# A hybrid encoder layer on one core: six of eight modulation vectors computed between the blocks of the input projection

## The chip, the cores and the metric

The kernel runs on 1 core of one Trainium2 chip. The metric is the device time of one execution in microseconds (us).

## What is computed

An encoder layer works on two requests of 1024 and 256 tokens (1280 rows of 1024). From a conditioning vector `c` per request eight modulation vectors are computed; the first two enter the norm ahead of the projection, the other six are used much later (gates, second norm, final norm).

```python
mod = jnp.dot(jax.nn.silu(c), w_ada) + b_ada            # 6 vectors of 1024
sh1, sc1, g1, sh2, sc2, g2 = jnp.split(mod, 6, axis=-1)
h = rmsnorm(x, ln1_g) * (1 + sc1) + sh1
proj = jnp.dot(h, w_in)                                  # 1024 -> 2304 columns
...                                                      # attention, w_out, MoE
x = x + g1 * jnp.dot(o, w_out)
h2 = rmsnorm(x, ln2_g) * (1 + sc2) + sh2
x = x + g2 * hier_moe(h2, ...)
modf = jnp.dot(jax.nn.silu(c), w_adaf) + b_adaf          # 2 more vectors
return rmsnorm(x, lnf_g) * (1 + scf) + shf
```

## The kernel before

Each stage is a block in which every engine has its own list of instructions, tied by semaphores; a stage ends with a barrier of all engines.

`stage_modulation` computes all eight vectors. The transposed silu(c) (`cT`, two columns per 128 rows) is TensorE's stationary operand; the weights of `w_ada` and `w_adaf` stream past as 64 tiles of 128 x 1024 (8 per vector, 512 KB each) through `ring`, six tiles deep (L162, matmul L252: two halves of 512 columns per tile). VectorE adds the bias (L229) and for three vectors scales by a norm weight (L234); POOL stores each row to `mods` in DRAM (L193). In the same stage `w_in` is loaded in 16 half tiles (`wraw`, two deep, L153), one after every fourth modulation tile; ACT casts each to `w_hi` (L206), VectorE writes the rest to `w_lo` (L217).

`stage_projection` walks over 10 tiles of 128 tokens. For each, ACT squares x (L394), POOL takes the reciprocal root (L370), VectorE makes `h` with the two vectors (L437, L440), TensorE transposes it (L514), and ACT and VectorE split it in two (L398, L399, L444). Then TensorE does five blocks of columns (L530): blocks 0 to 3 of 512 and block 4 of 256 columns, 24 matmuls each, each block into a PSUM bank of its own. ACT copies a block out (L415, L413), VectorE applies rope (blocks 0 and 1) or a head norm and rope (blocks 3 and 4: reduce L471, POOL's root L382, L475 to L490), SP stores it. VectorE's list per tile t: `h` of tile t+1 first, then the blocks in turn, at block 2 the split of the next `h`. The last tile takes its blocks as 3, 4, 0, 1, 2.

The instructions of an engine run in the order written; nothing reorders them. SP's first transfers in the projection (x, the two vectors, the head-norm weights, rope rows) are issued only behind the barrier.

## Time and profile before

| | |
|---|---|
| Median of 3 runs | 1788.64 us (1784.96 to 1791.53) |
| The profiled execution's own time | 1788.42 us |
| its span in the profile | 1786.5 us |
| TensorE busy, share of the span | 88% |
| VectorE / ACT / POOL busy | 64% / 50% / 16% |
| First projection matmul | 138.59 us |
| Mean granted TensorE clock | 0.934 |

Times in the rows are counted from the span's start. Busy shares are means over stages with different limits, so a stage is read from its own window. A matmul's duration includes the part that overlaps its neighbours: the distance from start to start is its price. PEld is TensorE's weight load, which runs beside the matmuls. The granted clock is 1.00 at 2.4 GHz and 0.50 at 1.2 GHz. In brackets stands how long an engine was idle before an instruction, and what ended that.

### The profile page before, as it was taken

Reading aid. Unit: us, or ns where it says so; the run is one execution under the profiler, and the core shown is the slowest. Engines: PE = TensorE matmul, PEld = TensorE weight load, DVE = VectorE, ACT = ScalarE, POOL = GpSimd, SP = SyncE. Lnnn points to the kernel's source line nnn. Section 1 sums busy time; section 2 is a strip of 40 time slices with the busy share of each in tenths; the row PEclk is TensorE's granted clock in tenths of the full one; section 3 lists DMA queues with packets and bytes.
Section 4 is the critical chain, followed back from the end, with each engine's and each line's share of the span. In section 5 each row is a group of like instructions: output and inputs, shape, how many; then the busy total and the mean of one; then the engine's idle time right before and its main releaser. Section 6 shows DMA issues by size and latency. Waiting matters only on the chain. (4 is left out here: it accounts for less than half of the span.)

```text
span 1786.5 us, 24637 instructions
## 1 busy us (share of the span) xinstructions
PE 1574.8 (88%) x7910; PEld 1248.9 (70%) x7910; DVE 1140.3 (64%) x1793; ACT 892.8 (50%) x1334; POOL 290.4 (16%) x348
## 2 busy tenths in 40 slices
PE   9969999987899899987489952999999999999954
PEld 1117888877899777776368842788888888888731
DVE  2223344434566588885444446789898998989738
ACT  2111222215566566665222211787878787878721
POOL 0000111112111233332200001101111010100034
PEclk9988999997999899998689975999999999999977
DMA  9961122219711211110342354699999999999755
GB/s 384 395 240 46 65 80 87 69 55 336 190 37 29 61 37 42 49 54 30 132 152 109 112 191 182 211 399 410 405 404 406 404 400 406 407 405 403 272 207 228
DMA packets 154637, 381.02 MB, mean 213 GB/s; under 512 B 34460, under 2 KB 61340, under 8 KB 154564
## 3 DMA queue, kind: packets, MB, share of 16 engines
q1 hardware_dynamic: 141860, 335.88, 51.0%
q0 software_dynamic: 8096, 27.42, 4.1%
q10 hardware_dynamic: 4608, 16.78, 2.3%
q8 instruction: 41, 0.67, 0.2%
q14 instruction: 32, 0.26, 0.0%
HBM read 320.80 MB, written 59.24 MB: 213 GB/s over the span
## 5 line engine op out<-in xcount | busy, mean ns | idle before, releaser
L1960 DVE TENSOR_TENSOR exp_w_lo<-ring_raw,exp_w_hi 128x1024 fp32r<-128x1024 f32 x376 | 438.2, 1221 | 46.6 <-ACT exp_w_hi L1904 42.3
L1904 ACT CAST exp_w_hi<-ring_raw 128x1024 fp32r<-128x1024 f32 x376 | 368.1, 1051 | 52.5 <-PEq L93 30.4
L530 PE MATMUL prj_pp<-in_w_hi,prj_hT_hi 128*128 128x512 f32 (+1 forms) x400 | 149.5, 374 | 2.4 <-DVE prj_hT_lo L444 2.4
L530 PE MATMUL prj_pp<-in_w_lo,prj_hT_hi 128*128 128x512 f32 (+1 forms) x400 | 148.3, 371 | 0.0
L530 PE MATMUL prj_pp<-in_w_hi,prj_hT_lo 128*128 128x512 f32 (+1 forms) x400 | 148.2, 371 | 0.0
L1131 DVE CUSTOM_DVE_ANT_0 gqa_s<-gqa_sc,gqa_zero 128x1024 f32<-128x1024 f32 (+1 forms) x80 | 84.0, 1061 | 56.4 <-PE gqa_sc L1251 39.8
L1093 ACT CAST gqa_p_hi<-gqa_tp 128x512 fp32r<-128x512 f32 x136 | 73.6, 589 | 80.1 <-PE gqa_tp L1267 80.0
L252 PE MATMUL mod_pm<-mod_ring,mod_cT 128*2 128x512 f32 x256 | 111.5, 598 | 0.3 <-DVE mod_cT L211 0.3
L790 DVE CUSTOM_DVE_ANT_0 dil_s<-dil_sc,dil_counts 128x256 f32<-128x256 f32 x144 | 55.4, 422 | 83.2 <-PE dil_sc L870 75.3
L1874 POOL COPY exp_rows<-route_tokens 128x1 int32 (+1 forms) x32 | 35.7, 1116 | 438.9 <-PE exp_txp L2011 438.9
L2027 PE MATMUL exp_pa<-exp_w_hi,exp_xT_hi 128*128 128x512 f32 x256 | 104.8, 409 | 2.4 <-DVE exp_xT_lo L1964 2.4
L2027 PE MATMUL exp_pb<-exp_w_hi,exp_xT_hi 128*128 128x512 f32 x256 | 102.1, 399 | 3.8 <-DVE exp_w_lo L1960 3.8
L2027 PE MATMUL exp_pa<-exp_w_hi,exp_xT_lo 128*128 128x512 f32 x256 | 102.1, 399 | 0.0
L2027 PE MATMUL exp_pb<-exp_w_hi,exp_xT_lo 128*128 128x512 f32 x256 | 101.9, 398 | 0.0
L2027 PE MATMUL exp_pa<-exp_w_lo,exp_xT_hi 128*128 128x512 f32 x256 | 101.8, 398 | 0.0
L2027 PE MATMUL exp_pb<-exp_w_lo,exp_xT_hi 128*128 128x512 f32 x256 | 101.7, 397 | 0.0
L1141 DVE TENSOR_TENSOR gqa_p_lo<-gqa_tp,gqa_p_hi 128x512 fp32r<-128x512 f32 x136 | 87.3, 683 | 1.3 <-ACT gqa_p_hi L1093 1.2
L530 PEld LDWEIGHTS prj_pp<-in_w_hi,prj_hT_hi 128*128 128x128 f32 x400 | 76.2, 190 | 15.3 <-DVE prj_hT_lo L444 2.8
L2038 PE MATMUL exp_py<-exp_w_hi,exp_hT_hi 128*128 128x512 f32 x256 | 84.5, 411 | 2.1 <-DVE exp_hT_lo L1969 2.1
L530 PEld LDWEIGHTS prj_pp<-in_w_hi,prj_hT_lo 128*128 128x128 f32 x400 | 76.0, 190 | 13.0
L530 PEld LDWEIGHTS prj_pp<-in_w_lo,prj_hT_hi 128*128 128x128 f32 x400 | 76.2, 190 | 12.4
L252 PEld LDWEIGHTS mod_pm<-mod_ring,mod_cT 128*2 128x2 f32 x256 | 21.7, 85 | 89.3 <-issue 85.0
(317 smaller groups left out, 3505.7 us busy)
## 6 DMA issues: line engine op xcount, KB each, us to landing
ring_raw<-in_w SPq DMA_DIRECT2D x376, 512.0 KB, 6.0
mod_ring<-in_w_ada SPq DMA_DIRECT2D x48, 512.0 KB, 6.8
y<-exp_y ACTq DMA_DIRECT2D x32, 512.0 KB, 7.1
y<-dil_zeros SPq DMA_DIRECT2D x1, 9728.0 KB, 31.4
mod_wraw<-in_w_in SPq DMA_DIRECT2D x16, 576.0 KB, 7.2
mod_ring<-in_w_adaf SPq DMA_DIRECT2D x16, 512.0 KB, 6.0
prj_x<-in_x_all SPq DMA_DIRECT2D x10, 512.0 KB, 3.6
q<-prj_stage SPq DMA_DIRECT2D x20, 256.0 KB, 2.0
```

The costliest lines, as they stand in the source:

```text
L252: mm = pe.matmul(pm[v % 2][:, j * HALF:(j + 1) * HALF], cT[:, k, :], ring[:, n % NR, j * HALF:(j + 1) * HALF], start=(k == 0), stop=(k == ...
L530: mm = pe.matmul(pp[n][:, 0:hi - lo], a[:, b, k, :], w[:, k, lo:hi], start=(k == 0 and w is w_hi and a is hT_hi), stop=(k == KC - 1 and a ...
L790: step = dve.tensor_tensor_reduce(s[:, n % 2, x, :], sc[n % 2][:, x * WIN:(x + 1) * WIN], counts[:, table, :], -SCALE, 3e38, ALU.add, ALU. ...
L1093: act.copy(*halves(p_hi, u, hh, half)).then_inc(hi_kept[half], 1)
L1131: step = dve.tensor_tensor_reduce(s[:, n % 2, c], sc[n % 2][:, c], zero[:].to_broadcast([P, w]), -SCALE, 3e38, ALU.add, ALU.min, neg_max[: ...
L1141: dve.tensor_tensor(lo, src, hi.bitcast(F32), ALU.subtract).then_inc(lo_kept[half], 1)
L1874: pool.tensor_copy(rows[:, b:b + 1], tokens[:, bass.ds(e, 1)]).then_inc(rows_ready, 1)
L1904: act.copy(w_hi[:, to, :], src).then_inc(hi_done, 1)
L1960: dve.tensor_tensor(w_lo[:, to, :], raw_at(e, c)[0], w_hi[:, to, :].bitcast(F32), ALU.subtract).then_inc(lo_done, 1)
L2027: mm = pe.matmul(out[:], a[:, b, k, :], w[:, to, r * FE:(r + 1) * FE], start=(k == 0 and w is w_hi and a is xT_hi), stop=(k == KC - 1 and ...
L2038: mm = pe.matmul(py[:, half * HALF:(half + 1) * HALF], a[:, k, :], w[:, to, half * HALF:(half + 1) * HALF], start=(k == 0 and w is w_hi an ...
```

## The change

- The first stage computes two vectors only (16 tiles), through a ring of three. The 16 half tiles of `w_in` follow them (no longer between them), through a `wraw` of three. VectorE adds the two rows and scales the second ahead of all 16 subtractions.
- The first two tiles of x, the rope rows and the head-norm weights are loaded inside the first stage, behind `w_in`'s fourth load; the two vectors are read back from `mods` behind its fourteenth. Their buffers (`First`) and `cT` outlive the stage.
- The other six vectors are computed in the projection, in 48 slots, one behind each block. A slot is half of a part of 256 columns: four matmuls of 256 columns with a two-column stationary operand, all parts in one PSUM bank `pm`. SP loads a slot's 512 KB two slots ahead; VectorE adds a finished part to its bias (`take_row`), SP stores it.
- The loops over the first six tiles are written out; `stage` is packed more tightly.

```diff
-    NR, NW = 6, 2
+    NR, NW = 3, 3
...
+            for n in range(NWC):
                 k, half = divmod(n, 2)
                 if n >= NW:
                     sp.wait_ge(lo_ready, n - NW + 1)
                 sp.dma_start(wraw[:, n % NW, :], w_in.rearrange("(p k) n -> p k n", k=KC)[:, k, half * WHALF:(half + 1) * WHALF]
                              ).then_inc(raw_loaded[n % NW], 16)
+                if n == NW:
+                    first.load_tiles(sp, x_all, rope_tab, qn_g, kn_g)
+                if n == NWC - 3:
+                    sp.wait_ge(row_stored, 32)
+                    first.load_mods(sp, mods, 0)
...
+    CW, KS, NR, LAG = 256, 4, 2, 0
+        PARTS = [(v, part) for v in range(len(vectors)) for part in range(D // CW)]
+        NSLOT = len(PARTS) * KC // KS
...
         @block.sync
                 for n in order(last):
+                    slot = 5 * t + order(last).index(n) + NR
+                    if slot < NSLOT:
+                        load_ring(slot)
+                    slot -= NR + LAG
+                    if slot >= 2 and slot % 2 == 0 and slot <= NSLOT:
+                        store_row(slot // 2 - 1)
+                    if slot >= 2 and slot % 2 == 1 and slot // 2 + 1 < len(PARTS):
+                        load_bias(slot // 2 + 1)
...
         @block.vector
+            def take_row(i):
+                dve.wait_ge(ring_used, (i + 1) * KC // KS)
+                dve.wait_ge(bias_loaded[i % 2], 16 * (i // 2 + 1))
+                r = row[:, i % 2, :]
+                dve.tensor_tensor(r, r, pm[0:2, 0:CW], ALU.add).then_inc(row_ready, 1)
...
                 for n in order(last):
+                    slot = 5 * t + order(last).index(n)
+                    if slot and slot % (KC // KS) == 0 and slot <= NSLOT:
+                        take_row(slot * KS // KC - 1)
                     if n != 2:
                         (norm_b if n >= 3 else rope_a)(t, b, u, n, last)
...
         @block.tensor
+            def modulate(i):
+                if i >= NSLOT:
+                    return
+                part, c = divmod(i, KC // KS)
+                pe.wait_ge(ring_loaded[i % NR], 16 * (i // NR + 1))
+                if part and c == 0:
+                    pe.wait_ge(row_ready, part)
+                for k in range(KS):
+                    mm = pe.matmul(pm[0:2, 0:CW], cT[:, 2 * (c * KS + k):2 * (c * KS + k) + 2], ring[:, i % NR, k, :], start=(c + k == 0), stop=(c * KS + k == KC - 1))
+                mm.then_inc(ring_used, 1)
...
                     if n == 2 and not last:
                         transposes(t + 1)
+                    modulate(5 * t + order(last).index(n))
```

In the instruction lists below, brackets name the semaphores waited for, by the first name their number had in the program (so `mod_raw_loaded2` is `hT_ready` in the projection now). First SP's list at the program's start; before, down to the third of `w_in`'s loads:

```order
L146 DMA mod_c<-in_c_all 2x1024
L162 DMA mod_ring<-in_w_ada 128x1024
L153 DMA mod_wraw<-in_w_in 128x1152
L162 DMA mod_ring<-in_w_ada 128x1024 x4
L153 DMA mod_wraw<-in_w_in 128x1152
L162 DMA mod_ring<-in_w_ada 128x1024
L162 DMA mod_ring<-in_w_ada 128x1024 [waits mod_ring_used] x3
L153 DMA mod_wraw<-in_w_in 128x1152 [waits mod_lo_ready]
```

and now, the whole stage:

```order
L143 DMA mod_c<-in_c_all 2x1024
L149 DMA mod_ring<-in_w_ada 128x1024 x3
L149 DMA mod_ring<-in_w_ada 128x1024 [waits mod_ring_used] x13
L156 DMA mod_wraw<-in_w_in 128x1152 x3
L156 DMA mod_wraw<-in_w_in 128x1152 [waits mod_lo_ready]
L236 DMA in_x<-in_x_all 128x1024
L237 DMA in_rope<-in_rope_tab 128x160
L238 DMA in_gqk<-in_qn_g 128x64
L156 DMA mod_wraw<-in_w_in 128x1152 [waits mod_lo_ready] x10
L242 DMA in_sh<-mods 128x1024 [waits mod_row_stored]
L243 DMA in_a<-mods 128x1024
L156 DMA mod_wraw<-in_w_in 128x1152 [waits mod_lo_ready] x2
```

Eight loads stood ahead of the first wait, three do now, and the loads of `w_in` all stand behind the ring's. Second, TensorE's list around block 4 of a tile; before:

```order
L530 MATMUL prj_pp<-in_w_lo,prj_hT_hi 128x512
L530 MATMUL prj_pp<-in_w_hi,prj_hT_lo 128x512
L530 MATMUL prj_pp<-in_w_hi,prj_hT_hi 128x256 [waits prj_squared4]
L530 MATMUL prj_pp<-in_w_lo,prj_hT_hi 128x256
L530 MATMUL prj_pp<-in_w_hi,prj_hT_lo 128x256
```

and now, around block 4 of the first tile and into block 0 of the second:

```order
L581 MATMUL prj_pp<-in_w_hi,prj_hT_lo 128x512
L564 MATMUL prj_pm<-prj_ring,in_cT 2x256 [waits prj_ring_loaded1]
L564 MATMUL prj_pm<-prj_ring,in_cT 2x256 x3
L581 MATMUL prj_pp<-in_w_hi,prj_hT_hi 128x256 [waits prj_squared4]
L581 MATMUL prj_pp<-in_w_lo,prj_hT_hi 128x256
L581 MATMUL prj_pp<-in_w_hi,prj_hT_lo 128x256
L564 MATMUL prj_pm<-prj_ring,in_cT 2x256 [waits prj_row_ready,prj_ring_loaded0]
L564 MATMUL prj_pm<-prj_ring,in_cT 2x256 x3
L581 MATMUL prj_pp<-in_w_hi,prj_hT_hi 128x512 [waits mod_raw_loaded2,mod_row_ready]
```

A slot stands behind each block; the one behind block 4 here is an even slot and waits for `row_ready`. Third, VectorE's list at a tile's start; before:

```order
L486 TENSOR_TENSOR prj_sq<-prj_stage,prj_rope 128x4x16 x2
L490 TENSOR_TENSOR prj_stage<-prj_t,prj_sq 128x128 [waits mod_ring_loaded2]
L437 SCALAR_TENSOR_TENSOR prj_h<-prj_x,prj_rstd,prj_a 128x1024 [waits mod_silued,mod_cT_copied]
L440 TENSOR_TENSOR prj_h<-prj_h,prj_sh 128x1024 [waits mod_ring_used]
L457 TENSOR_TENSOR prj_t<-prj_stage,prj_rope 128x128 [waits mod_raw_loaded0,prj_staged4,prj_copied0]
```

and now, at the third tile's start and, as the last two rows, behind block 3's last operation of the first tile:

```order
L515 TENSOR_TENSOR prj_stage<-prj_t,prj_sq 128x128 [waits mod_pad_made]
L462 SCALAR_TENSOR_TENSOR prj_h<-in_x,prj_rstd,in_a 128x1024 [waits in_mods_loaded,mod_cT_ready]
L465 TENSOR_TENSOR prj_h<-prj_h,in_sh 128x1024 [waits mod_cT_copied]
L521 TENSOR_TENSOR prj_row<-prj_row,prj_pm 2x256 [waits prj_bias_loaded0,prj_ring_used]
L482 TENSOR_TENSOR prj_t<-prj_stage,in_rope 128x128 [waits in_rope_loaded0,prj_staged4,mod_raw_loaded2]
L515 TENSOR_TENSOR prj_stage<-prj_t,prj_sq 128x512 [waits mod_pad_made]
L521 TENSOR_TENSOR prj_row<-prj_row,prj_pm 2x256 [waits prj_bias_loaded1,prj_ring_used]
```

The row's addition stands behind the whole work on the block before, at the third tile behind the next tile's `h` as well.

## Rows read from the trace of the kernel before

**Rows 1.** The page's 40 slices of the span, busy tenths:
```profile
PE   9969999987899899987489952999999999999954
...
DMA  9961122219711211110342354699999999999755
```

**Rows 2.** Windows: us, busy time per engine, clock, DMA share, GB/s:
```profile
7.00:20.00 13.00, 12.97 (x30) 2.38 (x29) 2.72 (x2) 1.82 (x2) 0.00 (x0) 1.00 1.03 413
...
180.00:300.00 120.00, 120.00 (x607) 102.36 (x606) 50.06 (x109) 25.72 (x52) 16.01 (x26) 1.00 0.18 65
```

**Rows 3.** Groups by line, 0 to 140 us: busy us, mean ns, idle before:
```profile
L252 PE MATMUL mod_pm<-mod_ring,mod_cT 128*2 128x512 f32 x256 | 111.5, 598 | 0.3 <-DVE mod_cT L211 0.3
...
L217 DVE TENSOR_TENSOR in_w_lo<-mod_wraw,in_w_hi 128x1152 fp32r<-128x1152 f32 x16 | 21.6, 1348 | 36.7 <-ACT in_w_hi L206 36.7
...
L206 ACT CAST in_w_hi<-mod_wraw 128x1152 fp32r<-128x1152 f32 x16 | 18.4, 1151 | 87.3 <-DMA mod_wraw<-in_w_in 87.3
```

**Rows 4.** Timeline, first stage: start us, duration us, engine, line, operation:
```profile
5.88 0.13 PEld L252 LDWEIGHTS mod_pm<-mod_ring,mod_cT 128*2 128x2 f32 x1 [0.72 <-issue]
...
6.73 0.13 PEld L252 LDWEIGHTS mod_pm<-mod_ring,mod_cT 128*2 128x2 f32 x1 [0.73 <-issue]
...
8.75 0.08 PEld L252 LDWEIGHTS mod_pm<-mod_ring,mod_cT 128*2 128x2 f32 x1 [0.35 <-issue]
...
9.18 0.09 PEld L252 LDWEIGHTS mod_pm<-mod_ring,mod_cT 128*2 128x2 f32 x1 [0.34 <-issue]
...
34.27 1.21 DVE L229 TENSOR_TENSOR mod_row<-mod_pm,mod_bias 2x1024 f32<-2x1024 f32 x1 [4.81 <-PE mod_pm L252]
```

**Rows 5.** The projection's matmul line: ns min/median/max, first and last start:
```profile
L530 PE MATMUL prj_pp<-in_w_hi,prj_hT_lo x400: 283/389/628, 139.6 to 396.1; 128*128 128x512 f32 x107, 128*128 128x256 f32 x27
```

**Rows 6.** DMA issues, 0 to 140 us: count, size, median us to landing:
```profile
prj_x<-in_x_all SPq DMA_DIRECT2D x3, 512.0 KB, 3.8
...
mod_wraw<-in_w_in SPq DMA_DIRECT2D x16, 576.0 KB, 7.2
```

**Rows 7.** Timeline, the seam between the stages:
```profile
119.42 0.52 POOL L193 DMA_DIRECT2D mods<-mod_row  x1 [14.46 <-DVE mod_row L234]
...
123.80 0.33 SPq L310 DMA_DIRECT2D prj_x<-in_x_all  x1
...
127.64 1.06 ACT L394 ACTIVATE prj_h<-prj_x 128x1024 f32<-128x1024 f32 x1 [18.54 <-DMA prj_x<-in_x_all]
...
129.15 0.57 POOL L370 TENSOR_TENSOR prj_rstd<-prj_ms,prj_neghalf 128x1 f32<-128x1 f32 x1
...
131.53 1.28 DVE L437 SCALAR_TENSOR_TENSOR prj_h<-prj_x,prj_rstd,prj_a 128x1024 f32<-128x1024 f32 x1 [12.40 <-DMA prj_gqk<-in_kn_g]
...
138.59 0.79 PE L530 MATMUL prj_pp<-in_w_hi,prj_hT_hi 128*128 128x512 f32 x1 [2.42 <-DVE prj_hT_lo L444]
```

**Rows 8.** Timeline of PE, blocks 3, 4 and 0 around one tile's end:
```profile
209.71 0.48 PE L530 MATMUL prj_pp<-in_w_hi,prj_hT_hi 128*128 128x512 f32 x1
...
215.27 0.28 PE L530 MATMUL prj_pp<-in_w_hi,prj_hT_hi 128*128 128x256 f32 x1
...
218.14 0.40 PE L530 MATMUL prj_pp<-in_w_hi,prj_hT_hi 128*128 128x512 f32 x1
...
223.61 0.39 PE L530 MATMUL prj_pp<-in_w_hi,prj_hT_hi 128*128 128x512 f32 x1
```

**Rows 9.** VectorE behind that block 3 (timeline), and a row-like operation (groups):
```profile
222.15 0.69 DVE L490 TENSOR_TENSOR prj_stage<-prj_t,prj_sq 128x512 f32<-128x512 f32 x1
...
227.33 1.23 DVE L440 TENSOR_TENSOR prj_h<-prj_h,prj_sh 128x1024 f32<-128x1024 f32 x1
...
L486 DVE TENSOR_TENSOR prj_sq<-prj_stage,prj_rope 128x256 f32<-128x256 f32 x20 | 7.5, 418 | 0.0
```

**Rows 10.** A short idle of PE after the projection (timeline), and its clock (windows):
```profile
423.44 0.63 PE L900 MATMUL dil_op<-dil_v_near,dil_pT 128*128 128x65 f32 x4 [1.84 <-DMA dil_v_sam<-v]
...
423.40:427.20 3.80, 3.76 (x24) 3.79 (x24) 1.45 (x5) 0.21 (x1) 0.00 (x0) 0.61 1.22 294
```

More of the change, by code:

```diff
@@ L113, in make_identity, with stage_modulation @@
                       pattern=[[-1, P]], channel_multiplier=1).then_inc(sem, 1)
-def stage_modulation(nc, w_hi, w_lo, c_all, w_ada, b_ada, w_adaf, b_adaf, ln1_g, ln2_g, lnf_g, w_in, mods):
-    NR, NW = 6, 2
+def stage_modulation(nc, w_hi, w_lo, cT, first, x_all, c_all, w_ada, b_ada, ln1_g, w_in, rope_tab, qn_g, kn_g, mods):
+    NR, NW = 3, 3
     WHALF = IN_COLS // 2
-    NC, NWC = 8 * KC, 2 * KC
-    vectors = [(w_ada, b_ada, v * D, {1: ln1_g, 4: ln2_g}.get(v)) for v in range(6)] + [
-        (w_adaf, b_adaf, 0, None), (w_adaf, b_adaf, D, lnf_g)]
-    scales = [v for v in range(8) if vectors[v][3] is not None]
+    NV, NC, NWC = 2, 2 * KC, 2 * KC
     with ExitStack() as ctx:
@@ L146, in _ @@
             sp.dma_start(c_sb[:], c_all).then_inc(c_loaded, 16)
-            def load_w_in(n):
+            for n in range(NC):
+                v, k = divmod(n, KC)
+                if n >= NR:
+                    sp.wait_ge(ring_used, n - NR + 1)
+                sp.dma_start(ring[:, n % NR, :], w_ada.rearrange("(p k) n -> p k n", k=KC)[:, k, v * D:(v + 1) * D]
+                             ).then_inc(ring_loaded[n % NR], 16)
+            for n in range(NWC):
                 k, half = divmod(n, 2)
@@ L201, in _ @@
             act.wait_ge(c_loaded, 16)
-            act.activation(row[:, 0, :], c_sb[:], ACT.Silu).then_inc(silued, 1)
+            act.activation(c_sb[:], c_sb[:], ACT.Silu).then_inc(silued, 1)
             for n in range(NWC):
@@ L210, in _ @@
             dve.wait_ge(cT_ready, 1)
-            dve.tensor_copy(cT[:].rearrange("p k s -> p (k s)"), pc[:, 0:2 * KC]).then_inc(cT_copied, 1)
-            def split_lo(n):
+            dve.tensor_copy(cT[:, 0:2 * KC], pc[:, 0:2 * KC]).then_inc(cT_copied, 1)
+            for v in range(NV):
+                dve.wait_ge(ring_used, (v + 1) * KC)
+                dve.wait_ge(bias_loaded[v], 16)
+                dve.tensor_tensor(row[:, v, :], row[:, v, :], pm[v][:], ALU.add).then_inc(row_ready, 1)
+            dve.wait_ge(row_ready, 2)
+            dve.wait_ge(norm_w_loaded, 16)
+            dve.scalar_tensor_tensor(out=row[:, 1, :], in0=row[:, 1, :], scalar=1.0, in1=norm_w[:], op0=ALU.add, op1=ALU.mult
+                                     ).then_inc(scaled, 1)
+            for n in range(NWC):
                 k, half = divmod(n, 2)
@@ L286, in stage_projection, with tiles @@
         bank_read = copied[:3] + squared[3:]
-        LOOPS, LAST = 3, NT - 1
-        def tiles(eng, body, steps=None, per=None):
-            with eng.Fori(0, LOOPS) as i:
-                if steps:
-                    steps.enter(i, per)
-                for b in range(2):
-                    body(2 * i + b, b, i, 0, False)
-                if steps:
-                    steps.leave(LOOPS)
-            for t in range(2 * LOOPS, NT):
+        LAST = NT - 1
+        PLACE = (slice(0, 512), slice(512, 1024), None, slice(1024, 1536), slice(1536, 1792))
+        vectors = [(w_ada, b_ada, v * D, {4: ln2_g}.get(v)) for v in range(2, 6)] + [(w_adaf, b_adaf, 0, None), (w_adaf, b_adaf, D, lnf_g)]
+        PARTS = [(v, part) for v in range(len(vectors)) for part in range(D // CW)]
+        SCALED = [i for i, (v, _) in enumerate(PARTS) if vectors[v][3] is not None]
+        NSLOT = len(PARTS) * KC // KS
+        ring = m.sb("ring", [P, NR, KS, CW])
+        row, norm_w = m.sb("row", [2, 2, CW]), m.sb("norm_w", [2, CW])
+        pm = m.ps("pm", (P, HALF))
+        ring_loaded, bias_loaded = m.sems("ring_loaded", NR), m.sems("bias_loaded", 2)
+        ring_used, row_ready, scaled, norm_w_loaded, row_stored = (
+            m.sem(n) for n in ("ring_used", "row_ready", "scaled", "norm_w_loaded", "row_stored"))
+        def tiles(eng, body):
+            for t in range(NT):
                 body(t, t % 2, t // 2, int(t + 1 >= NT0), t == LAST)
@@ L348, in body @@
                         sp.wait_ge(staged[n], t + 1)
[L349 to L350 removed]
+                    rows = values[:].rearrange("p h d -> p (h d)") if n == 2 else stage[:, PLACE[n]]
+                    sp.dma_start(dst[bass.ts(t, P), c:c + w], rows).then_inc(stored[n], 16)
                 if not peeled or t + 2 < NT:
@@ L467, in norm_b @@
                 W = H * HD
-                v = stage[:, BLOCKS[n][0]:BLOCKS[n][0] + W]
+                v = stage[:, PLACE[n].start:PLACE[n].start + W]
                 v3 = v.rearrange("p (h d) -> p h d", d=HD)
@@ L502, in body @@
                         split_lo(t + 1, 1 - b)
-            tiles(dve, body, own, 2 * 8)
+            tiles(dve, body)
         @block.tensor
```

165 lines of the change are left out of this document (81 added, 84 removed).

## The prediction

> **What bounds the kernel now.** I read the 40 slices of the profile's page first, then the windows table for each stage, then the groups by line, then the timeline at the seams. In the slices [rows 1] TensorE is at nine tenths or more over the first two slices and again over the projection; DMA is full in the first two slices (9 9) and nearly idle from the fourth on. So two stages stand behind one another: one that TensorE and the DMA queues fill together, one that TensorE fills alone. The windows say it in numbers [rows 2]: from 7 to 20 us PE is busy 12.97 of 13 us with the DMA share at 1.03; from 180 to 300 us PE is busy 120 of 120 us at full clock and DMA is at 0.18.
>
> The first stage has 256 matmul records at a mean of 598 ns that overlap; what counts is their distance [rows 3, 4]. The weight loads start 0.43 us apart (8.75, 9.18), and each tile of 512 KB has four records (two halves, two passes each), so a tile costs TensorE 4 x 0.43 = 1.72 us, 64 tiles 110 us, which is the stage. At the start the same records stand 0.81 to 0.85 us apart (5.88, 6.73): that is the slow one of the two clock levels (1.2 GHz), and the price doubles with it. A price that follows the clock is TensorE's own and not the DMA's.
>
> The projection then runs its matmuls block after block until the last starts at 396.1 us [rows 5].
>
> **First stage: what is removed.** 48 of 64 tiles leave it. TensorE still starts at 5.07 us. A ring of three gives one tile per third of landing plus use: a 512 KB load with nothing else on the queues lands in 3.8 us [rows 6], so (3.8 + 1.72 + 0.1)/3 = 1.87 us per tile, a little slower than TensorE's 1.72. Over 13 tiles that is +2 us; against it stands that before's first tiles shared the queues with eight loads issued ahead, and now with three. Before, sixteen tiles were done when the second vector's addition began, at 34.3 us [rows 4]; I take 35.
>
> The Trainium skill, "DMA: Bandwidth & Descriptors", section "Anatomy of one DMA — SWDGE (gpsimd) path", gives a DMA as 2.0 us plus bytes/436e3, for another issuing engine than SP; by it, as an estimate, a tile would land in 3.2 us, the ring would not be the limit, and the first stage would end some 5 us earlier than by my sum. The row with 3.8 us differs, and the sum goes by the row.
>
> Then w_in. VectorE now does the vector's addition and scaling first (2 x 1.21 us [rows 4], so until 37.4) and the first subtraction ends at 38.8. Only then is w_in's fourth load issued. From here one buffer's round is landing (about 4.0 us for 576 KB, an estimate from the 3.8 us row and its size), cast 1.15 and subtraction 1.35 us [rows 3], and 0.2 us of semaphores and issue: 6.7 us, with three buffers 2.24 us per load, where the DMA alone would need 1.4 (576 KB at 413 GB/s [rows 2]). So neither TensorE nor the DMA bounds this stretch; the ring's round does. Loads 3, 6, 9, 12 and 15 follow in one buffer: 38.8 + 5 x 6.7 = 72.3 us, and the tiles of x, the rope rows and the two broadcast vectors put 2.3 MB between them: I add 2 us, 74 us. The bounds: if DMA alone set it, 16 + 16 tiles and 2.3 MB are 20 MB, 49 us at 413 GB/s, and the stage ends near 53; if each w_in load landed in 7.2 us as under the full queues of before [rows 6], near 90. I take 74, since the 3.8 us row is the one on quiet queues.
>
> **The seam.** The barrier: before, the last row's store is issued at 119.42 and SP's next transfer at 123.80 [rows 7]; that holds the store's landing, so I take 2 us for the barrier itself. Behind it the chain to the first matmul was 127.64 (ACT's square) to 138.59 [rows 7]. In it VectorE waited for broadcast loads from 129.72 (rstd done) to 131.53; those are landed now, as x is. So 10.95 - 1.8 = 9.2 us. First projection matmul: 74 + 2 + 0.1 + 9.2 = 85.3 us instead of 138.6: **-53.3 us** (bounds -74 and -37). TensorE idles longer before it, but the clock was already low there in before (the matmuls at 138.6 us are slow either way), so that costs nothing new.
>
> **The projection: what is added.** 48 slots of four matmuls with 256 columns, two passes each: 8 records of half the columns of a first-stage record, 8 x 0.215 = 1.72 us. The column work is the same as that taken out of the first stage: 48 x 1.72 = 82.5 us moved, nothing saved. Nothing in the projection hides it: PE has no gap there [rows 2], and instructions on one engine run in order. Two changes of kind of matmul and a semaphore per slot come on top; the nearest row is the eight transposes between two blocks: the block behind them takes 5.56 us (209.71 to 215.27), one behind a block 5.47 (218.14 to 223.61) [rows 8], so 0.1 us. 48 x 1.8 = **+86.4 us** (bounds 82.5 and 91, at 1.9 a slot).
>
> The slots' loads (25 MB) run at a DMA share of 0.18 [rows 2], are issued two slots ahead, and have at least 11 us until their use where SP is held longest (by the rows' stores behind block 3); I cost them at nothing. If that cover were gone, each late slot would hold TensorE by what is left of some 4 us.
>
> **The new wait.** There is one accumulator for the slots' result. An even slot starts a new part, and TensorE waits there for VectorE's addition of the part before. VectorE's list puts that addition ahead of the work on the same slot's block, so behind all the work on the block before. Who is late? From the end of block 3 at 215.27 [rows 8]: VectorE's block-3 work ends at 222.84 and the next tile's h at 228.56 [rows 9]; the addition takes about 0.42 us (the 128 x 256 row [rows 9]) and 0.1 us to be seen.
> - Even slot behind block 4 (even tiles): TensorE is there after a slot and block 4 (2.87 us, 215.27 to 218.14): 1.8 + 2.87 = 4.7 us. VectorE's row is there at 7.6 + 0.5 = 8.1. Wait 3.4 us, in tiles 0, 2, 4, 6, 8 and, with the last tile's order, once more: 6 x 3.4 = 20.4.
> - Even slot behind block 0 of an even tile: TensorE comes at 1.8 + 2.87 + 1.8 + 5.47 = 11.9; the row comes behind h, at 13.3 + 0.5 = 13.8. Wait 1.9 us, four times: 7.6.
> - Behind blocks 1, 2 and 3 VectorE's work before it is rope (under 2 us) or the short split, and TensorE arrives 7 us later: no wait.
>
> Sum **+28 us** (bounds 0, if VectorE's chain were shorter than in this trace, and 34). Queued behind the waiting matmuls is the next tile's block 0, for which ACT, VectorE and SP in turn wait, so it goes to the end in full.
>
> **The clock in the waits.** After 1.84 us of idle [rows 10] the granted clock of the next 3.8 us was 0.61, back in part at the 1.2 GHz level; that cost 3.8 x 0.39 = 1.5 us. At the projection's start the slow stretch cost about 2.9. I take 2 us for a fall, and three falls in ten waits: **+6 us** (bounds 0 and 20). [...]
>
> Sum: -53.3 + 86.4 + 28 + 6 = +67 us on the profiled execution's own 1788.42 us, which stands within 0.02% of the runs' median 1788.64: **1855 us**, 3.7% slower. A measurement of this kernel can tell about 0.5% (9 us) from no change.
>
> **Rivals.**
> 1. *The row waits do not arise* (VectorE gets to the addition in time, as the waits fall where other work covers them). For it: VectorE is busy 50 of 120 us in the projection [rows 2]. Against: the rows' own times above, which are a chain through ACT and POOL and do not get shorter when TensorE slows. Then no clock falls either: 1788 - 53 + 86 = 1821 us.
> 2. *Not slower:* the 0.43 us distance is the tiles' arrival and not TensorE, so a slot is cheap. The place is the slot; with the projection's own 0.227 us per 512 columns (5.47/24) a slot would be about 1.0 us, 48 us in all, 1783 us if the rows came in time as well. It decides below (53.3)/48 = 1.1 us per slot. For it: DMA is at 1.03 in the same window [rows 2]. Against: the even distance, its doubling with the clock [rows 4], and that the waits grow as slots shrink.
> 3. *Every wait drops the clock:* ten falls at 2 us instead of three, 1869 us; with a first stage 8 us longer 1877.
>
> **Chances.** The forecast 0.66 (1836 to 1872), rival 1 0.15, rival 2 0.06, rival 3 0.13. Of rival 2 I count 0.03 as faster by over 0.5% and 0.03 as no change; everything else is slower, 0.94. The range that takes in rival 1 and most of rival 3: 1814 to 1878.
>
> **What would show it.** Right: the first projection matmul near 85 us; the w_in casts 2.2 us apart from 40 us on, with ACT waiting for DMA; 384 records of slot matmuls 0.215 us apart; PE waiting for the row addition some ten times, 3.4 and 1.9 us; the last projection matmul near 463 us (396 + 67). Wrong: slots at half that distance, a first matmul before 70 us, PE waiting for the slots' ring, or no wait for the rows.

## The result, and the profile after

The changed kernel takes 1883.47 us (median of 4 runs, 1882.98 to 1884.83) against 1789.07 us for the kernel before in the same job: **5.3% slower**, ratio 1.0531 with a 95% interval of 1.0511 to 1.0552. The forecast was 1855 us, with a range of 1814 to 1878, so the measured time lies above the range. The sign and the mechanism came out as forecast; the sizes of two terms did not, and one term was missing. The profiled execution has a span of 1881.0 us against 1786.5, so 94.5 us have to be found.

Two marks split them: the first projection matmul starts at 96.87 us instead of 138.59 (-41.7), and the last at 488.6 instead of 396.1 (+92.5); what follows the projection is 2 us longer. Between these two marks the projection went from 257.5 us to 391.7.

The page's slices show both halves; they answer to [rows 1] (47.0 us per slice here):

```profile
PE   6089999998689989989748994399999999999955
...
PEclk9589999999799989999868996599999999999978
DMA  6624333442593121111034236279999999999856
```

The second slice, which before had PE at nine tenths and DMA full, now has PE at nothing and DMA at six tenths: neither sets the pace there. In the projection (the third slice to the tenth) PE is at eight or nine tenths as before, with the slots' work among it.

**The first stage.** The window from 15 to 42 us (as in [rows 2]: us; busy time of PE, PEld, DVE, ACT, POOL; clock; DMA share; GB/s), then the timeline to the first projection matmul (start, duration, engine, line, operation):

```profile
15.00:42.00 27.00, 21.50 (x48) 3.14 (x46) 1.65 (x2) 0.96 (x1) 0.52 (x1) 1.00 0.80 271
```

```profile
39.65 0.59 PE L220 MATMUL mod_pm<-mod_ring,in_cT 128*2 128x512 f32 x1 [1.54 <-DMA mod_ring<-in_w_ada]
...
41.56 1.21 DVE L197 TENSOR_TENSOR mod_row<-mod_row,mod_pm 2x1024 f32<-2x1024 f32 x1 [17.12 <-PE mod_pm L220]
...
48.58 23.58 SPq L156 DMA_DIRECT2D mod_wraw<-in_w_in  x10
49.33 1.15 ACT L187 CAST in_w_hi<-mod_wraw 128x1152 fp32r<-128x1152 f32 x1 [3.93 <-DMA mod_wraw<-in_w_in]
...
56.50 1.15 ACT L187 CAST in_w_hi<-mod_wraw 128x1152 fp32r<-128x1152 f32 x1 [6.02 <-DMA mod_wraw<-in_w_in]
...
72.20 0.43 SPq L242 DMA_DIRECT2D in_sh<-mods  x1
...
78.92 1.15 ACT L187 CAST in_w_hi<-mod_wraw 128x1152 fp32r<-128x1152 f32 x1 [3.30 <-DMA mod_wraw<-in_w_in]
...
82.89 1.15 ACT L187 CAST in_w_hi<-mod_wraw 128x1152 fp32r<-128x1152 f32 x1 [2.83 <-DMA mod_wraw<-in_w_in]
...
84.08 2.77 DVE L206 TENSOR_TENSOR in_w_lo<-mod_wraw,in_w_hi 128x1152 fp32r<-128x1152 f32 x2 [2.62 <-ACT in_w_hi L187]
...
87.71 1.06 ACT L419 ACTIVATE prj_h<-in_x 128x1024 f32<-128x1024 f32 x1 [2.26 <-PEq L93]
...
96.87 0.80 PE L581 MATMUL prj_pp<-in_w_hi,prj_hT_hi 128*128 128x512 f32 x1 [2.42 <-DVE prj_hT_lo L469]
```

- The second row addition starts at 41.56, where the forecast had 35. PE is busy 21.5 of 27 us with the DMA share at 0.80, where before it was busy throughout with DMA at 1.03: it waits for tiles, but the queues are not full either. With three buffers a tile takes 2.26 us on the mean (from the first record at 5.12 to 0.43 us behind the last one's start at 40.93, over 16; 2.23 without the first tile, which ran at the low clock), not the 1.87 taken.
- The loads of x, rope rows and head-norm weights are issued between 45.68 and 48.58, ahead of `w_in`'s fifth load; its cast comes only at 56.50, 7.2 us behind the one before. The two vectors (72.20) do the same to the last loads: gaps of 3.30 and 2.83 us.
- Between these two places the casts are 2.3 us apart (62.99 to 74.47, five distances), the ring's round as forecast (2.24).
- The first subtraction ends at about 45.3 and the last at 86.85 (forecast 38.8 and 74): 41.5 us, where five rounds of 6.7 us make 33.5. The barrier takes 0.86 us (forecast 2), and from ACT's square to the first matmul it is 9.2 us, as forecast.

**The projection.** PE's timeline of two places in the changed kernel: a slot behind block 4 that has to wait, with the block after it, and an undisturbed block with its slot.

```profile
128.49 1.89 PE L564 MATMUL prj_pm<-prj_ring,in_cT 128*2 128x256 f32 x8
...
136.45 3.57 PE L564 MATMUL prj_pm<-prj_ring,in_cT 128*2 128x256 f32 x8 [3.05 <-DVE prj_row L521]
139.95 0.80 PE L581 MATMUL prj_pp<-in_w_hi,prj_hT_hi 128*128 128x512 f32 x1
...
146.88 1.89 PE L564 MATMUL prj_pm<-prj_ring,in_cT 128*2 128x256 f32 x8
...
186.09 0.51 PE L581 MATMUL prj_pp<-in_w_hi,prj_hT_hi 128*128 128x512 f32 x1
...
191.56 0.40 PE L581 MATMUL prj_pp<-in_w_hi,prj_hT_lo 128*128 128x512 f32 x1
191.89 1.89 PE L564 MATMUL prj_pm<-prj_ring,in_cT 128*2 128x256 f32 x8
193.71 0.50 PE L581 MATMUL prj_pp<-in_w_hi,prj_hT_hi 128*128 128x512 f32 x1
```

An undisturbed slot costs 1.82 us (191.89 to 193.71), a block with 512 columns 5.80 (186.09 to 191.89) where it was 5.47 [rows 8]. The slot at 136.45 waited 3.05 us for the row, then took 3.50 us instead of 1.82, and the block behind it 6.93 instead of 5.80: the clock had fallen. The windows of this slot and of the one at 215.95, which had waited 3.04 us, show the granted clock (the third number from the end) at 0.50 and at 1.00:

```profile
136.40:139.90 3.50, 3.45 (x8) 0.88 (x8) 2.31 (x8) 0.93 (x2) 1.61 (x4) 0.50 0.21 77
215.90:217.70 1.80, 1.75 (x8) 0.62 (x8) 0.68 (x3) 0.93 (x2) 1.35 (x4) 1.00 0.39 146
```

What the slot at 136.45 waited for, on VectorE's timeline: the chain of block 3 (reduction, POOL's root, four rope operations), and at its end the row's addition.

```profile
129.71 0.69 DVE L496 TENSOR_REDUCE prj_ss<-prj_sq 128x8 f32<-128x512 f32 x1 [6.40 <-ACT prj_sq L445]
132.44 0.69 DVE L500 TENSOR_TENSOR prj_stage<-prj_stage,prj_rs 128x512 f32<-128x512 f32 x1 [2.05 <-POOL prj_rs L407]
...
135.29 0.69 DVE L515 TENSOR_TENSOR prj_stage<-prj_t,prj_sq 128x512 f32<-128x512 f32 x1
135.90 0.40 DVE L521 TENSOR_TENSOR prj_row<-prj_row,prj_pm 2x256 f32<-2x256 f32 x1
```

And PE's waits over the whole projection (total us, times, longest):

```profile
PE prj_pm L564 <- DVE prj_row L521: 23.2, 10, 3.1
PE prj_pp L581 <- DVE prj_hT_lo L469: 2.4, 1, 2.4
```

PE never waits for the slots' ring. The projection's +134.2 us, by parts: 48 slots x 1.82 = 87.4; the blocks with their transposes 13.5 (about 0.33 us for each of 512 columns, but only 0.07 for each of 256: 2.94 instead of 2.87); ten waits, by how much longer the stretch from the block ahead to the slot is, 24.3 (PE's idle time alone is the 23.2 above); slow slots and slow matmuls behind them after five of the six long waits 9.4. The first block of all, at the low clock in both kernels, is 0.4 shorter. That makes 134.2.

### The profile page after: what moved, and what is told of

It reads as the page before. It is cut to its first block and busy times, and to the rows that moved or that the text cites. A ratio compares the mean times of both kernels' runs of the same rounds, so it can differ in the third digit from the quotient of the medians.

```text
span 1881.0 us, 24899 instructions
## 1 busy us (share of the span) xinstructions
PE 1604.8 (85%) x8102; PEld 1261.4 (67%) x8102; DVE 1142.7 (61%) x1817; ACT 893.4 (47%) x1334; POOL 283.3 (15%) x334
## 5 line engine op out<-in xcount | busy, mean ns | idle before, releaser
L581 PE MATMUL prj_pp<-in_w_hi,prj_hT_hi 128*128 128x512 f32 (+1 forms) x400 | 156.1, 390 | 2.4 <-DVE prj_hT_lo L469 2.4
L440 ACT COPY prj_stage<-prj_pp 128x512 f32<-128x512 f32 (+1 forms) x40 | 21.3, 533 | 246.7 <-PE prj_pp L581 246.7
L564 PE MATMUL prj_pm<-prj_ring,in_cT 128*2 128x256 f32 x384 | 98.4, 402 | 23.2 <-DVE prj_row L521 23.2
L581 PEld LDWEIGHTS prj_pp<-in_w_hi,prj_hT_hi 128*128 128x128 f32 x400 | 76.4, 191 | 38.8 <-issue 23.1
```

What stands on the lines that cost most here:

```text
L440: act.copy(stage[:, PLACE[n]], pp[n][:, 0:hi - lo]).then_inc(copied[n], 1)
L564: mm = pe.matmul(pm[0:2, 0:CW], cT[:, 2 * (c * KS + k):2 * (c * KS + k) + 2], ring[:, i % NR, k, :], start=(c + k == 0), stop=(c * KS + k ...
L581: mm = pe.matmul(pp[n][:, 0:hi - lo], a[:, b, k, :], w[:, k, lo:hi], start=(k == 0 and w is w_hi and a is hT_hi), stop=(k == KC - 1 and a ...
```

## The experiments

Thirteen kernels, each beside runs of the kernel before on its own chip (its medians there: 1789.94, 1791.11, 1790.91 and 1790.48 us).

### The row's addition, earlier in VectorE's list

```diff
                 dve.tensor_reduce(ss8[:, 0:H], sq[:, 0:W].rearrange("p (h d) -> p h d", d=HD), AX.X, ALU.add).then_inc(reduced, 1)
+                slot = 5 * t + order(last).index(n) + 1
+                if slot % (KC // KS) == 0 and slot <= NSLOT:
+                    take_row(slot * KS // KC - 1)
...
-                    if slot and slot % (KC // KS) == 0 and slot <= NSLOT:
+                    if slot and slot % (KC // KS) == 0 and slot <= NSLOT and not behind_norm(t, n, last):
```

> The changed kernel with one part altered: where the block before an even slot is 3 or 4, VectorE adds the finished part right after that block's first reduction, while it waits for POOL's root, instead of behind the block's whole work. Theory (the row waits and the clock falls they cause cost 24 + 9 us): TensorE's waits for the row addition go from 23 us in ten to under 3, no slow slot is left behind block 4, and the time is about 1850 us (33 less than the change). Rival (the waits only move, since VectorE's chain is what paces the tile): the waits turn up elsewhere and the time stays within 10 us of 1883.

Measured: 1849.71 us, ratio to before 1.0327 (1.0289 to 1.0365); span 1845.5, so 35.5 us less than the changed kernel, 33.6 of them in the projection (358.1 us). VectorE's timeline and the slots' line (ns min/median/max):

```profile
128.39 0.69 DVE L496 TENSOR_REDUCE prj_ss<-prj_sq 128x8 f32<-128x512 f32 x1 [6.40 <-ACT prj_sq L445]
129.10 0.41 DVE L527 TENSOR_TENSOR prj_row<-prj_row,prj_pm 2x256 f32<-2x256 f32 x1
```

```profile
L570 PE MATMUL prj_pm<-prj_ring,in_cT x384: 377/379/380, 103.4 to 442.5; 128*2 128x256 f32 x192
```

The addition now runs in the 2 us in which VectorE waits for POOL's root. No wait of a slot is left, and no slot record is longer than 380 ns (634 in the changed kernel), so the slow slots go with the waits. The two terms together, 24.3 + 9.4 = 33.7, agree with the 33.6.

### The kernel before with its loops written out

```diff
-            with eng.Fori(0, LOOPS) as i:
...
-            for t in range(2 * LOOPS, NT):
+            for t in range(NT):
```

> The kernel before, only the projection's loops over the first six tiles written out. In the change each 24-matmul block of 512 columns takes 5.79 us where it took 5.47 before; 48 blocks make 15 us that the forecast had at 5. Theory (the switch between two kinds of matmul does it): blocks stay at 5.47 us here, the time within 3 us of before. Rival (the written-out instruction stream does it): blocks go to about 5.7 us and the time rises by 10 to 15 us.

Measured: 1791.01 us, ratio 1.001 (0.9992 to 1.0028); the projection runs from 139.37 to 395.65, and its 512-column matmuls are 0.2267 to 0.2282 us apart as before. The written-out loops are not what made the blocks longer.

### One matmul of four per slot

```diff
-                for k in range(KS):
+                for k in range(1):
```

It leaves out three quarters of the sums of the six vectors.

> The changed kernel with only the first of the four matmuls of each slot (so three quarters of the six vectors' sums are left out); loads, waits and switches stay. Theory (a slot's price is TensorE's own, 0.215 us a record): slots go from 1.82 to about 0.53 us, 48 x 1.29 = 62 us less; the row waits grow as TensorE arrives earlier, by 1.3 us behind block 4 (six) and 2.6 behind block 0 (four), 18 us in all; the time is near 1840 us. The blocks keep their 5.79 us. Rival (the slot's price is its load): slots stay near 1.8 us and the time near 1883.

Measured: 1847.82 us (one run), span 1845.8. Slots on PE's timeline, then PE's wait:

```profile
111.49 0.59 PE L564 MATMUL prj_pm<-prj_ring,in_cT 128*2 128x256 f32 x2
...
132.99 1.01 PE L564 MATMUL prj_pm<-prj_ring,in_cT 128*2 128x256 f32 x2 [4.45 <-DVE prj_row L521]
```

```profile
PE prj_pm L564 <- DVE prj_row L521: 41.3, 10, 4.4
```

A slot takes 0.52 us instead of 1.82, while its 512 KB load is the same: the price is TensorE's. That saves 48 x 1.30 = 62.4 us, but only 32 came out of the projection. 18.1 went into longer waits, since VectorE's row comes no earlier. The other 12 are the clock: behind every one of the ten waits (4.3 to 4.5 us behind block 4, about 3.8 behind block 0) the next block took 7.0 to 7.7 us from its first to its last start instead of 5.47, and the six slots behind block 4 took 0.94 instead of 0.52: 21.7 us in all, against 9.4 in the changed kernel.

### The slots' loads left out

```diff
-                    if slot < NSLOT:
-                        load_ring(slot)
...
-                pe.wait_ge(ring_loaded[i % NR], 16 * (i // NR + 1))
+                pe.wait_ge(ring_loaded[i % NR], 16)
```

The loads of slots 2 to 47 are left out; the six vectors are made from the first two slots' weights.

> The changed kernel without the loads of slots 2 to 47: all slots use the weights of the first two (so the six vectors are wrong sums). Theory (the slots' loads are hidden and do not disturb): slots 1.82 us, blocks 5.79, the time within 5 us of 1883. Rival (the loads' writes slow the blocks): blocks fall back to 5.5 us, and the time is about 14 us lower.

Measured: 1944.4 us (one run), and that time says nothing: an overflow stage with 60 TensorE records runs from 1824.7 us on, which has none in the changed kernel (with other vectors the experts are probably routed otherwise; that was not looked at). The projection can be read alone: 99.21 to 491.97 us, waits of 23.3 us in ten, and block distances as in the changed kernel. The 25 MB of loads disturb it by nothing that can be seen; the forecast's zero for them stands.

### `w_in`'s loads between the vectors' tiles again

```diff
-            for n in range(NWC):
-                k, half = divmod(n, 2)
...
+                if n % 3:
+                    load_w_in(done)
+                    done += 1
+            for n in range(done, NWC):
+                load_w_in(n)
```

VectorE does five subtractions ahead of each row addition and six behind; the x tiles follow `w_in`'s eleventh load, the vectors the last.

> The changed kernel with the first stage's lists mixed: w_in's loads are issued from the start, two per three vector tiles, VectorE subtracts in between, the tiles of x behind the eleventh w_in load and the two vectors behind the last. Same bytes, same buffers. Theory (the stretch of w_in is set by one buffer's round and its late start, not by the DMA): the last subtraction ends near 58 us instead of 86.9, the first projection matmul at about 70, the time about 28 us lower, 1855. Rival (the DMA or TensorE sets the stage): it stays above 80 us.

Measured: 1859.19 us (one run). The first projection matmul, on PE's timeline:

```profile
75.97 0.79 PE L592 MATMUL prj_pp<-in_w_hi,prj_hT_hi 128*128 128x512 f32 x1 [2.42 <-DVE prj_hT_lo L480]
```

21 us earlier than in the changed kernel, 6 less than expected (PE now waits 11.3 us for tiles, sharing the queues); the total fell by 24. So in the changed kernel the two kinds of load stood behind one another without need.

### The early loads moved out of `w_in`'s way

```diff
+                if n == NR - 1:
+                    first.load_tiles(sp, x_all, rope_tab, qn_g, kn_g)
...
-                if n == NW:
-                    first.load_tiles(sp, x_all, rope_tab, qn_g, kn_g)
-                if n == NWC - 3:
+                if n == NWC - 1:
```

> The changed kernel with two groups of loads moved on SP's list: x, rope rows and head-norm weights from behind w_in's fourth load to behind the ring's third, the two vectors from behind w_in's fourteenth load to behind its last. Theory (the two groups stand in w_in's way: ACT waited 6.0 us for w_in's fifth load and 3.3 and 2.8 us for its last three, where 1.2 is usual): these gaps close, the last subtraction ends 6 to 9 us earlier, the time near 1876. Rival (they only share the queues' bandwidth): the gain is under 3 us.

Measured: 1882.2 us (one run). The first projection matmul comes at 92.8 instead of 96.87 (-4.1), short of the 6 to 9 expected, and the last 3.1 earlier. The total is lower by only about 1, which one run can't tell from nothing; by the total the rival holds. (All six long waits lowered the clock here, five in the changed kernel.) The gap of 6 us ahead of the fifth cast is gone (49.55, then 52.08), but the three casts before it come 1.2 to 1.6 us later, the rounds from 61 to 76 us are 2.2 to 2.7 us each, and the last cast still waits 3.25 us for its load. Moving 2.3 MB of loads about within a stretch that waits on loads gives back some 4 of the 8 us that they cost.

### The kernel before, with the early loads alone

```diff
+            first.load_tiles(sp, x_all, rope_tab, qn_g, kn_g)
+            sp.wait_ge(row_stored[0], 16)
+            sp.wait_ge(row_stored[1], 16)
+            first.load_mods(sp, mods, 0)
...
-            load_x(0, 0)
-            load_mods(0)
```

All eight vectors stay in the first stage with the ring of six; the biases are loaded straight into the rows, to make room.

> The kernel before with one part of the change alone: the first two tiles of x, the rope rows, the head-norm weights and the two vectors are loaded ahead of the barrier, here behind the first stage's last ring load. All eight vectors stay in the first stage (the bias is loaded into the row itself to make room). Theory: the chain from the barrier to the first projection matmul goes from 14.8 to 9.3 us and nothing else changes, 1784 us, 0.3% faster than before. Rival (the loads delay the ring's last tiles by as much): no difference.

Measured: 1784.10 us (12 runs), ratio to before 0.9964 (0.9949 to 0.9979). The first projection matmul:

```profile
133.53 0.80 PE L539 MATMUL prj_pp<-in_w_hi,prj_hT_hi 128*128 128x512 f32 x1 [2.42 <-DVE prj_hT_lo L453]
```

5.1 us earlier than [rows 7]. Of the whole change this is the one part found worth having by itself: this kernel is faster than both the kernel before and the changed one.

### Both slots of a part behind every second block

```diff
-                    modulate(5 * t + order(last).index(n))
+                    slot = 5 * t + order(last).index(n)
+                    if slot % 2:
+                        modulate(slot - 1)
+                        modulate(slot)
```

> The changed kernel with both slots of a part behind the same block, so behind every second block: the same 384 records, 24 changes of kind instead of 48, and VectorE has one block more for the addition. Theory (a change of kind costs a block 0.32 us beside the slot's 1.82, and the row waits vanish): the 24 blocks behind no slot go back to about 5.5 us, 24 x 0.32 = 8 us less, the waits and their clock falls 33 less: about 1843. Rival (the dearer blocks come from something else in the slots): all blocks stay at 5.79 and the time is near 1850.

Measured: 1840.99 us (one run), span 1839.0, 42 less than the changed kernel. PE's timeline:

```profile
138.28 3.62 PE L564 MATMUL prj_pm<-prj_ring,in_cT 128*2 128x256 f32 x16
141.83 0.50 PE L581 MATMUL prj_pp<-in_w_hi,prj_hT_hi 128*128 128x512 f32 x1
```

No wait for a row is left (VectorE has two blocks' time), and half of the changes of kind are gone: a pair of slots takes 3.55 us from start to start (138.28 to 141.83), 0.09 less than two of 1.82. Neither forecast of the blocks was met: a block with no slot on either side takes 5.61 us, one with a slot on one side about 5.70. It also splits the longer block in two. Behind a slot the first matmul of a block lasts 0.34 us to the next, and the last one 0.32 to 0.33 where a slot follows; at seams without a slot both are 0.23. That is the change of kind, 0.20 us per slot, beside the 0.09 within the 1.82. The distance in between, 0.2335 us, stayed in every block, also far from a slot.

What happens at a change of kind stands on PEld's timeline, here around the slot at 191.89 of the changed kernel:

```profile
191.33 0.19 PEld L581 LDWEIGHTS prj_pp<-in_w_hi,prj_hT_lo 128*128 128x128 f32 x1
191.89 0.30 PEld L564 LDWEIGHTS prj_pm<-prj_ring,in_cT 128*2 128x2 f32 x3 [0.36 <-issue]
...
193.71 0.19 PEld L581 LDWEIGHTS prj_pp<-in_w_hi,prj_hT_hi 128*128 128x128 f32 x1 [0.44 <-issue]
```

Within a kind, a weight load starts together with the matmul ahead of it (191.33) and is hidden by it. At both changes it starts only 0.3 us behind the start of the last matmul (191.56, then 193.40), right ahead of its own matmul. From a block to the transposes it is not held up so: their first load starts at 199.18, together with the last matmul of the block. So the row taken in [rows 8] has less of this cost. Why the load is held up at a slot, no run here shows.

### Where the projection's tiles lie

The 0.2332 us against 0.227 is a term of its own, and neither the loops, the loads nor the number of slot matmuls moved it. What was left: `cT` and `First` stand ahead of the projection's tiles in memory now, and by their sizes `hT_hi` lies 34 x 256 + 64 bytes further on in each partition (counted from the stage's first tile it is 71 x 256 + 64, the number in the expectations). Three runs change nothing but such a distance: `cT`'s tile gets more columns, or an unused tile goes ahead in the kernel before.

```diff
-        cT, first = m.sb("cT", [P, 2 * KC + 0]), First(m)
+        cT, first = m.sb("cT", [P, 2 * KC + 16]), First(m)
```

> The changed kernel with 64 bytes more in each partition behind the vector cT, which all 16 of its columns sit in; nothing else is touched, so that the transposed activation and all other tiles of the projection lie 64 bytes further on, where they stood before the change in their distance to a multiple of 128 bytes. Theory (place in memory): the pitch of the projection's 512-column matmuls, 0.2332 us in every block of the changed kernel whether a slot stands ahead or not, against 0.227 us before, comes from where the tiles lie. Then it falls back to 0.227: 40 blocks x 23 x 0.0062 = 5.7 us less, 1877 to 1878 us. Rival (the slots slow the whole stretch, by code or by what TensorE last held): pitch 0.2332 and 1883 us, no change.

The same, `2 * KC + 48`:

> The changed kernel with cT taking 256 bytes in each partition instead of 64. The runs so far: the 512-column pitch is 0.227 us in both kernels whose projection tiles lie where they lay before or 18,176 bytes (71 x 256) further on, 0.2332 where they lie 64 bytes beyond a multiple of 256 from there (the changed kernel, and the kernel before with 64 bytes ahead), 0.2323 where it is 128 bytes beyond. Theory (the distance to a multiple of 256 bytes counts): pitch 0.227, the blocks 5.7 us shorter, 1877 to 1878 us. Rival (a larger multiple counts, or the place of the tiles against those of the weights): pitch above 0.23 and 1879 to 1883 us.

The kernel before with 64 bytes ahead:

```diff
+        shift = m.sb("shift", [P, 16])
         x = m.sb("x", [P, 2, D])
```

> The kernel before with an unused tile of 64 bytes in each partition ahead of the projection's tiles. Theory (place in memory): the 512-column pitch rises from 0.227 to 0.2332 us, 5.7 us over the projection, 1795 us (ratio 1.003). Rival: pitch 0.227 and 1789 us.

The first and the last matmul of one 512-column block on PE's timeline, 23 distances, in the kernel before, the kernel before with 64 bytes (with the block of 256 columns behind it), the changed kernel with 64 and with 192 bytes more:

```profile
184.12 0.48 PE L530 MATMUL prj_pp<-in_w_hi,prj_hT_hi 128*128 128x512 f32 x1
...
189.45 0.39 PE L530 MATMUL prj_pp<-in_w_hi,prj_hT_lo 128*128 128x512 f32 x1
```

```profile
211.88 0.48 PE L531 MATMUL prj_pp<-in_w_hi,prj_hT_hi 128*128 128x512 f32 x1
...
217.34 0.39 PE L531 MATMUL prj_pp<-in_w_hi,prj_hT_lo 128*128 128x512 f32 x1
217.57 0.28 PE L531 MATMUL prj_pp<-in_w_hi,prj_hT_hi 128*128 128x256 f32 x1
...
220.40 0.39 PE L531 MATMUL prj_pp<-in_w_hi,prj_hT_hi 128*128 128x512 f32 x1
```

```profile
221.12 0.50 PE L581 MATMUL prj_pp<-in_w_hi,prj_hT_hi 128*128 128x512 f32 x1
...
226.56 0.40 PE L581 MATMUL prj_pp<-in_w_hi,prj_hT_lo 128*128 128x512 f32 x1
```

```profile
191.85 0.50 PE L581 MATMUL prj_pp<-in_w_hi,prj_hT_hi 128*128 128x512 f32 x1
...
197.20 0.40 PE L581 MATMUL prj_pp<-in_w_hi,prj_hT_lo 128*128 128x512 f32 x1
```

5.33, 5.46, 5.44 and 5.35 us; the changed kernel itself has 5.47 (186.09 to 191.56). The first of the 23 distances, behind a slot or transposes, is 0.32 to 0.34 us in all of them; the other 22 give the distances of the table, which puts them beside the places, counted from where `hT_hi` lay before:

| Kernel | Place of hT_hi | Distance | Time, ratio to before |
|---|---|---|---|
| before | 0 | 0.227 to 0.228 us | 1 |
| before, early loads alone | 34 x 256 | 0.227 to 0.228 | 0.9964 (0.9949 to 0.9979) |
| before, 64 bytes ahead | 64 | 0.233 | 1.003 (1.0017 to 1.0043) |
| changed | 34 x 256 + 64 | 0.233 | 1.0531 (1.0511 to 1.0552) |
| changed, 64 more | 34 x 256 + 128 | 0.232 | 1.0489 (1.0472 to 1.0507) |
| changed, 192 more | 35 x 256 | 0.227 to 0.229 | 1.0474 (1.0451 to 1.0496) |

So the theory of the place holds in both directions for the matmuls of 512 columns, and its first form (multiples of 128 bytes) fell with the run of 64 more bytes. 40 blocks x 23 x 0.0055 us make 5 us. The blocks of 256 columns go the other way and give some of it back: 2.83 us with 64 bytes ahead (217.57 to 220.40), 2.87 before (215.27 to 218.14 [rows 8]). The times alone would not have shown the place. The last row's kernel (1874.67 us) is 8.8 us faster than the changed one, and in the profiled executions its projection is 7.9 us shorter: about 4 by the place, 3.2 by the clock (four of its six long waits were followed by a slow slot, not five) and 0.4 in the first block. The kernel with 64 more bytes is 4 us faster than the changed one at nearly the same distance; there too only four of six waits lowered the clock. Which of the tiles has to lie so (the transposed activations or another that moved with them), and what happens 192 bytes beyond a multiple, wasn't tried.

### Everything that helped, together

The interleaved loads and the paired slots with `2 * KC + 16`, and then with `2 * KC + 112` columns.

> Everything that helped the changed kernel in one: w_in loaded two for every three vector tiles from the start, both slots of a part together behind every second block, and the 64 bytes. The single gains were 24 us (interleaved), 42.5 us (paired), and 5.7 us forecast for the place in memory: 1883.5 - 24 - 42.5 - 5.7 = 1811 us by one theory of the pitch, 1817 by the other. Both stay above the kernel before (1789), because what is left of the slots is TensorE's own time, 48 x 1.72 = 82.5 us, against at most some 62 us that the first stage can still give up (first projection matmul at about 76 instead of 138.6). The rival to that, that the stage's end would come earlier still and bring it to 1789 or below, needs the first matmul before 55 us.

> The kernel with w_in's loads interleaved and the slots paired, with cT taking 512 bytes instead of the 128 of the run before it: the projection's tiles then lie at a multiple of 512 bytes from where they lay before. Theory (the place alone sets the pitch): pitch 0.227 in the 512-column blocks that stand behind no slot, 40 x 23 x 0.0053 = 4.9 us less than the 1819.4 us of that run: 1814 to 1815 us, still 25 us above the kernel before. Rival (the slots themselves hold part of the pitch up): 0.2323 and 1819 us.

Measured: 1819.38 us, ratio 1.0159 (1.0135 to 1.0183), and 1815.80 us, 1.0139 (1.0119 to 1.0160). Both fit the theory of the place by their traces (projection 352 us with the first, 348 with the second); the two times alone, with intervals that overlap, would not decide. The projection's line of the second (first and last start):

```profile
L592 PE MATMUL prj_pp<-in_w_hi,prj_hT_lo x400: 278/390/629, 77.0 to 423.6; 128*128 128x512 f32 x107, 128*128 128x256 f32 x27
```

The first matmul comes 62.6 us earlier than before (75.97), the last 27.5 later. The projection is 90 us longer: 24 pairs of slots at 3.55 us are 85.2, and 24 changes of kind at 0.20 us 4.8. With every wait, slow slot and misplaced tile gone, the slots' own time is still more than the first stage gave up.

## Why the prediction was right in sign and 28 us short

Two steps failed: what the first stage gives up (-53.3 forecast, -41.7 measured), and what a slot does to the blocks around it (0.1 us forecast for the change between two kinds of matmul, 0.28 measured, a part of it by the place of the tiles). By the prediction's own steps, on the profiled execution (sum forecast +67, measured +94.5):

1. **"PE has no gap there", slots at 1.8 us: right in kind.** A slot by itself is 1.82 us, and TensorE's own by the run with one matmul of four. The rival in which the slot is cheap needed 1.1 us and fell.
2. **"First projection matmul ... 85.3 us": the term of -53.3 was mis-sized, -41.7 measured,** 11.6 us of the miss. `w_in`'s round held (2.3 us against 2.24). What failed stood on either side of it. The ring of three took 2.26 us a tile instead of 1.87, and the row was 6.5 us late; a landing of 4.4 us, the median measured, makes 2.07 of it by the prediction's own sum, and the rest stays open. And I gave the loads of x and the vectors "2 us", by their bytes, in a stretch where a buffer's round counts: there they cost some 6 us more than that. The barrier was 1.2 us cheaper than taken.
3. **"so 0.1 us" for the change of kind: mis-sized, 0.28 us per block on the mean,** and the slot's own 1.82 had no room for it in the 1.8: 48 x 1.82 + 13.5 - 86.4 = 14.5 us of the miss. The row taken, transposes ahead of a block, does not show it: 0.20 us are the change between the two kinds of matmul, ahead of and behind each slot (9.6 us in all), and 0.13 us per 512-column block, less what the 256-column blocks gain, come from the place of the tiles (about 4 us), which no row of the kernel before could show and which the forecast did not have.
4. **The row waits, +28: right, 24.3.** Ten of them, six of 3.05 us (3.4 forecast) and four of 1.2 (1.9 forecast), at the places named, gone when the row is added earlier. The rival without waits fell.
5. **The clock, +6 for three falls: 9.4 for five.** The waits of 1.2 us were followed by no slow slot, those of 3.05 by one in five cases of six. The size of a fall was met (1.9 us on the mean, 2 taken); how many of the ten waits would bring one was a guess, as no row showed it. The third rival, a fall in all ten, needs longer waits: the run with one matmul of four had 3.8 and 4.4 us and ten falls. The Trainium skill, "TensorE: Matmul & The Clock Gate", section "HAM oscillation — how this bites in real kernels", has a kernel in which waits for DMA of some 3 to 5 us each make the next burst start at the low clock. The trace agrees for those ten and for five of these six waits; of waits as short as the four of 1.2 us that section says nothing.
6. **The slots' loads, nothing: right,** as the run without them shows.

The rest of the account: waits 3.7 us less than forecast, clock 3.4 more, 0.4 less in the projection's first block, and 2 us behind the projection. That is 27.4 of the 27.5. Of the two prices weighed for a tile's landing neither was met: 3.2 us, an estimate by the Trainium skill ("DMA: Bandwidth & Descriptors", section "Anatomy of one DMA — SWDGE (gpsimd) path"), and the row's 3.8, which the sum took. In the first stage's ring the median from issue to landing was 4.4 us (the page's DMA issues: count, size, median us), further from the skill's figure than from the row:

```profile
mod_ring<-in_w_ada SPq DMA_DIRECT2D x16, 512.0 KB, 4.4
```

The range failed because its upper end rested on the clock's rival and left the two mis-sized terms at the values taken: with the bounds that the text itself gives for the first stage (-37) and for the slots (91 us) the same sum is 88 us, 1876, and it had no term for the place of the tiles.

## What to carry to other kernels

Work on an engine that is busy throughout is moved, not hidden: price both places by that engine's start-to-start distances, and what the first place gives up only counts if another resource (here a ring's round and loads issued in its way) doesn't hold the end in its stead. A loop that is added between two others waits where its result is consumed in the slowest engine's list order; look first for a gap in that list (here the wait for POOL's root) before changing buffers. When a change adds a tile ahead of others in memory, compare the distances of untouched matmuls before and after.

## What the runs showed of the hardware that I had not expected

- The same matmuls of 128 x 512 stood 0.227 us apart or 0.232 to 0.233, by where the projection's tiles lay in their partitions: at multiples of 256 bytes from the old place the lower value, 64 bytes beyond one the higher in a kernel with slots and in one without, and 128 bytes beyond one 0.232. Those of 128 x 256 went the other way: 0.119 to 0.120 us at the multiples, 0.113 to 0.118 at 64 bytes beyond.
- A slot of two-column matmuls between blocks of 128-column ones costs 0.20 us beyond its own 1.82: the first matmul behind it 0.34 us instead of 0.23, the last ahead of it 0.33 instead of 0.23. Another 0.09 us lie within the 1.82 (eight records 0.216 us apart are 1.73).
- In the traces of the six kernels that kept the row waits as they were, the clock fell after 31 of 36 waits of 3.0 to 3.1 us (four times in six with 64 and with 192 bytes more, five in the changed kernel, all six in the others) and after none of 24 waits of 1.1 to 1.2 us: a wait of the longer size has no fixed price.
